# Sixteen modulation slots among a mixer's projections, and two buffers for its decay matrices

**Profiler page.** One profiled execution on the slowest core, in us unless ns is written; L12 is line 12 of the kernel. 1 busy time (PEld: TensorE's weight loads), 2 busy tenths in 40 slices (PEclk: granted clock), 3 DMA queues, 4 the chain that ended last, 5 costly groups with the idle time before them and its releaser, 6 DMA issues.

```text
span 2822.8 us, 39467 instructions
## 1 busy us (share of the span) xinstructions
PE 2684.5 (95%) x14416; PEld 2196.5 (78%) x14416; DVE 1924.3 (68%) x2538; ACT 1517.1 (54%) x2202; POOL 18.1 (1%) x20
## 2 busy tenths in 40 slices
PE   7987899999999899989999999999999999999997
PEld 3843578888755799959999866888888888888886
DVE  2565655553337677575554656699898989989896
ACT  3321442322245544355443435578787877878785
POOL 0000000000000000000000100000000000000000
PEclk9987899999999999999999989999999999999999
DMA  6247422222121244413454221499999989989993
GB/s 255 103 185 293 177 75 90 104 90 101 69 84 57 94 176 176 170 45 135 180 183 176 105 90 60 170 374 354 339 375 351 368 347 367 353 340 375 347 371 136
DMA packets 80644, 581.53 MB, mean 206 GB/s; under 512 B 8848, under 2 KB 10128, under 8 KB 10128
## 3 DMA queue, kind: packets, MB, share of 16 engines
q1 hardware_dynamic: 80528, 579.90, 54.6%
HBM read 578.82 MB, written 1.05 MB: 205 GB/s over the span
## 4 chain that ended last, share of the span: by engine, by line
PE 85%; DVE 8%; ACT 3%; DMA 2%; issue 1%; POOL 0%; SPq 0%; ACTq 0%; DVEq 0%
PE ps L2428 7%; PE ps L2430 7%; PE ps L2429 7%; PE ps L276 7%; PE ps L278 7%; PE ps L277 7%; PE ps L2455 4%; PE ps L2457 4%; PE ps L2456 4%; PE ps L1060 3%; PE ps L1058 3%; PE ps L1059 3%; DMA ring<-in_stream_dram 2%; DVE parts L251 2%; PE ps L381 1%
## 5 line engine op out<-in xcount | busy, mean ns | idle before, releaser
L251 DVE TENSOR_TENSOR parts<-ring,parts 128x1024 fp32r<-128x1024 f32 x294 | 357.6, 1224 | 414.5 <-ACT parts L242 402.1
L242 ACT ACTIVATE parts<-ring 128x1024 fp32r<-128x1024 f32 x294 | 307.7, 1054 | 440.1 <-PE ps L278 207.2
L276 PE MATMUL ps<-parts 128*128 128x256 f32 (+1 forms) x1472 | 474.5, 322 | 8.7 <-DVE arena L1130 5.4
L277 PE MATMUL ps<-parts 128*128 128x256 f32 (+1 forms) x1472 | 470.0, 319 | 0.0
L278 PE MATMUL ps<-parts 128*128 128x256 f32 (+1 forms) x1472 | 469.9, 319 | 0.0
L2653 DVE TENSOR_TENSOR parts<-ring,parts 128x1024 fp32r<-128x1024 f32 x280 | 332.3, 1222 | 11.9 <-ACT parts L2495 0.3
L2495 ACT ACTIVATE parts<-ring 128x1024 fp32r<-128x1024 f32 x280 | 291.9, 1061 | 55.8 <-PE ps L2430 47.3
L276 PEld LDWEIGHTS ps<-parts 128*128 128x128 f32 x1472 | 280.6, 191 | 33.3 <-DVE arena L1130 9.5
L2428 PE MATMUL ps<-parts 128*128 128x512 f32 x752 | 297.0, 395 | 0.5 <-DVE parts L2653 0.5
L277 PEld LDWEIGHTS ps<-parts 128*128 128x128 f32 x1472 | 280.9, 191 | 20.0 <-issue 0.2
L278 PEld LDWEIGHTS ps<-parts 128*128 128x128 f32 x1472 | 280.8, 191 | 19.4
(11 more groups left out here) (409 smaller groups left out, 4771.4 us busy)
## 6 DMA issues: line engine op xcount, KB each, us to landing
ring<-in_stream_dram SPq DMA_DIRECT2D x380, 1024.0 KB, 5.8
h<-in_stream_dram SPq DMA_DIRECT2D x112, 1024.0 KB, 7.1
arena<-in_stream_dram SPq DMA_DIRECT2D x56, 1024.0 KB, 6.9
x<-in_x_dram SPq DMA_DIRECT2D x1, 2048.0 KB, 8.1
tab<-in_table_dram SPq DMA_DIRECT2D x1, 1724.5 KB, 11.2
out_dram<-x SPq DMA_DIRECT2D x1, 1024.0 KB, 4.8
tab<-in_table_dram SPq DMA_DIRECT2D x1, 184.5 KB, 2.9
arena<-in_table_dram SPq DMA_DIRECT2D x1, 144.0 KB, 13.8
```

The lines of the kernel that those rows point to most:

```text
L242: nc.scalar.activation(self.w_lead[:, self.buffer(g)], units(ring[:, n % NS, :])[:, g % UPS], ACT.Copy)\
L251: nc.vector.tensor_tensor(self.w_rest[:, self.buffer(g)], units(ring[:, n % NS, :])[:, g % UPS], self.w_lead[:, self.buffer(g)].bitcast(F3 ...
L276: nc.tensor.matmul(dst, wl[:, k, :], xl, start=(k == 0), stop=False)
L277: nc.tensor.matmul(dst, wl[:, k, :], xr, start=False, stop=False)
```

**Starting point.**

| | before |
|---|---|
| median of three runs | 2816.75 us (2814.24 to 2820.36) |
| the profiled execution's own time | 2824.67 us |
| its span in the trace | 2822.8 us |
| TensorE busy (PE) | 2684.5 us, 95% |
| VectorE busy (DVE) | 1924.3 us, 68% |
| ScalarE busy (ACT) | 1517.1 us, 54% |
| chain of waits, by engine | PE 85%, DVE 8%, ACT 3%, DMA 2% |

**Computes.**

```python
for layer in range(DEPTH):
    mod_l = jnp.split((jax.nn.silu(c) @ ada_w[layer] + ada_b[layer])[:, None, :], 6, axis=-1)
    mod_c = jnp.split(jax.nn.silu(c_ctx) @ ada_w[layer] + ada_b[layer], 6, axis=-1)
    ...

def _ab_project(h, w_in, gate_bias):
    a, g, q, k, v, o, gates = _split_cols(h @ w_in, AB_SIZES)   # 512 512 256 256 512 512 16
    ...

# one direction of one head, in chunks; state (c_mat, n_vec, m)
    log_d = jnp.where(lower, b[..., :, None] - b[..., None, :] + li[..., None, :], -jnp.inf)
    m_row = jnp.maximum(log_inter, jnp.max(log_d, axis=-1))
    s = jnp.einsum('bhid,bhjd->bhij', qj, kj) * jnp.exp(log_d - m_row[..., None])
    ...
    h = num / jnp.maximum(jnp.abs(den), jnp.exp(-m_row))[..., None]

def merge(p, h_seq):
    u = _dwconv(a * jax.nn.sigmoid(g), conv_w, conv_b)
    u = jax.nn.silu(_layer_norm(u, ln_g, ln_b))
    ...
```

**Modification.** The stream's order in the mixer becomes: projection slot 0, then each further projection slot followed by two modulation slots, up to sixteen of these, then the other 24. TensorE multiplies two modulation slots after each first unit of a projection slot, from the second slot on. Each pass then has three modulation slots. The decay matrix has two buffers, one of them in the space of the projection's split inputs, which are no longer needed by then. The next pass's row of gates is made before this pass's values, and its diagonal blocks are masked right after this pass's product of decay and scores; the next head's scores follow the values. The convolution's taps begin among the first projections, 24 of 124, as soon as a block's input is there; those within the passes are spread anew.

```diff
 PLAN = [
-    ("ada_first", 8), ("ab_gates", 1), ("ab", 10), ("ada_later", 40), ("ab_out", 4),
+    ("ada_first", 8), ("ab_gates", 1), ("mixer", 50), ("ab_out", 4),
 ...
+BETWEEN = 16
+MIXER = [("ab", 0)]
+for _n in range(1, 10):
+    MIXER += [("ab", _n)] + [("ada", _m) for _m in range(2 * _n - 2, min(2 * _n, BETWEEN))]
+MIXER += [("ada", _m) for _m in range(BETWEEN, 40)]
 ...
-    EACH = LATER * KD // (2 * HEADS_M)
+    EACH = (LATER * KD - BETWEEN) // (2 * HEADS_M)
 ...
-        dec = dec.rearrange("p (j t) -> p j t", j=4)
+        decs = [a.rearrange("p (j t) -> p j t", j=4) for a in (dec, parts_f[:, 0:4 * NTOK])]
 ...
         # TensorE
+            def between(g):
+                if g % UPS == 0:
+                    eng.wait_ge(slot_read, slot_at("ab", g // UPS) + 1)
+                    for kind, n in MIXER[MIXER.index(("ab", g // UPS)) + 1:MIXER.index(("ab", g // UPS + 1))
+                                         if g // UPS < 9 else 0]:
+                        later_product(pe, n)
 ...
                 C.unit(pe, 8 + n, ps[:, bank, :])
+                between(8 + n)
 ...
+            row(0)
+            scores(0)
             for i in range(2 * HEADS_M):
                 hd, d = i // 2, i % 2
-                if d == 0:
-                    if i:
-                        eng.wait_ge(sem("m_weights_ready"), i)
-                    for j in range(4):
-                        t0 = 0 if j < 2 else T
-                        mm = nc.tensor.matmul(ps[:, j, t0:NTOK], ...)
-                if i:
-                    eng.wait_ge(sem("m_decay_ready"), i)
-                mm = nc.tensor.matmul(ps[:, 4, :], ident[...].to_broadcast([HEADS_M, P]), neg[rr, :], ...)
-                mm.then_inc(sem("m_scores_done"), 1)
-                for n in range(EACH * i, EACH * (i + 1)):
+                for n in range(BETWEEN + EACH * i, BETWEEN + EACH * (i + 1)):
                     later_product(pe, n)
+                if i + 1 < 2 * HEADS_M:
+                    row(i + 1)
 ...
-                        mm = nc.tensor.matmul(ps[:, 5 + t // 2, c:c + V_M + 1], dec[:, j, t * P:(t + 1) * P],
+                        mm = nc.tensor.matmul(ps[:, 5 + t // 2, c:c + V_M + 1], decs[i % 2][:, j, t * P:(t + 1) * P],
 ...
                 mm.then_inc(sem("m_h_done"), 1)
+                if d == 1 and hd + 1 < HEADS_M:
+                    scores(hd + 1)
 ...
         # ScalarE
-                eng.wait_ge(sem("m_scores_done"), i + 1)
-                if i:
-                    eng.wait_ge(sem("m_h_done"), i)
+                dec = decs[i % 2]
+                eng.wait_ge(sem("m_row_done"), i + 1)
+                if i >= 2:
+                    eng.wait_ge(sem("m_h_done"), i - 1)
 ...
         # VectorE
+            for b in range(4):
+                for c in range(2):
+                    C.rest(dve, 2 * b + C.buffers + c)
+                    if b:
+                        taps(4, b)
 ...
-                taps(2 if piece else 5)
-            taps(10)
-            each = -(-len(order) // (4 * HEADS_M))
+                taps(3 if piece else 6)
+            taps(6)
+            each = -(-(4 * TAPS - sum(made)) // (4 * HEADS_M - 3))
 ...
+            diagonal(0)
             for i in range(2 * HEADS_M):
 ...
                 taps(each)
                 eng.wait_ge(sem("m_decay_ready"), i + 1)
+                eng.wait_ge(sem("m_scores_done"), hd + 1)
 ...
                 ins.then_inc(sem("m_weights_ready"), 1)
+                if i + 1 < 2 * HEADS_M:
+                    diagonal(i + 1)
                 taps(each)
```

More of the change, by code:

```diff
@@ L193, in slots_read, with slot_at, ada_read @@
         eng.wait_ge(slot_read, BASE[stage] + n)
+    def slot_at(stage, n):
+        return BASE["mixer"] + MIXER.index(("ab", n)) if stage == "ab" else BASE[stage] + n
+    def ada_read(eng, n):
+        eng.wait_ge(slot_read, BASE["mixer"] + MIXER.index(("ada", n)) + 1)
     def units(slot):
@@ L231, in lead @@
                 return
-            n = BASE[self.stage] + g // UPS
+            n = slot_at(self.stage, g // UPS)
             act.eng.wait_ge(weights_ready[n % NS], 16 * (n // NS + 1))
@@ L265, in unit @@
             if g % UPS == UPS - 1:
-                slots_read(pe.eng, self.stage, g // UPS + 1)
+                pe.eng.wait_ge(slot_read, slot_at(self.stage, g // UPS) + 1)
             else:
-                assert pe.slots.n == BASE[self.stage] + g // UPS
+                assert pe.slots.n == slot_at(self.stage, g // UPS)
                 pe.slots.n += 1
@@ L369, in program @@
     LATER = 2 * 6 * D // WIDE - 1
-    EACH = LATER * KD // (2 * HEADS_M)
+    EACH = (LATER * KD - BETWEEN) // (2 * HEADS_M)
     ROWS = 32 * (GROUPS - 1) + 2
     def ended(i):
-        return [m for m in range(LATER) if EACH * i <= KD * (m + 1) - 1 < EACH * (i + 1)]
+        early = [i] if i < BETWEEN // KD else []
+        return early + [m for m in range(BETWEEN // KD, LATER)
+                        if BETWEEN + EACH * i <= KD * (m + 1) - 1 < BETWEEN + EACH * (i + 1)]
     def ada_product(pe, k, bank):
@@ L429, in later_row_out @@
     def later_row_out(act, m):
-        slots_read(act.eng, "ada_later", KD * (m + 1))
+        ada_read(act.eng, KD * (m + 1) - 1)
         if m >= 2:
@@ L614, in tensor @@
                     C.unit(pe, 2 * b + c, ps[:, 2 * (b % 2) + c, :])
+                    between(2 * b + c)
             for n, bank in enumerate((5, 6, 0, 1)):
@@ L632, in tensor @@
                 mm.then_inc(C.G["product"], 1)
+                between(12 + j)
             eng.wait_ge(sem("m_qk_ready"), 4)
@@ L638, in tensor @@
                 C.unit(pe, 16 + n, ps[:, bank, :])
+                between(16 + n)
             eng.wait_ge(sem("m_v_ready"), 4)
@@ L645, in tensor, with scores @@
             eng.wait_ge(sem("table_ready"), 16)
+            def scores(hd):
+                half = slice(64 * (hd % 2), 64 * (hd % 2) + 64)
+                if hd:
+                    eng.wait_ge(sem("m_weights_ready"), 2 * hd)
+                for j in range(4):
+                    t0 = 0 if j < 2 else T
+                    mm = nc.tensor.matmul(ps[:, j, t0:NTOK], qk[half, 2 + hd // 2, j * P:(j + 1) * P],
+                                          qk[half, hd // 2, t0:NTOK], start=True, stop=True)
+                mm.then_inc(sem("m_scores_done"), 1)
@@ new lines, in row @@
+            def row(i):
+                hd, d = i // 2, i % 2
+                rr = slice(64 * d, 64 * d + HEADS_M)
+                if i:
+                    eng.wait_ge(sem("m_decay_ready"), i)
+                nc.tensor.matmul(ps[:, 4, :], ident[rr, 64 * d + hd:64 * d + hd + 1].to_broadcast([HEADS_M, P]),
+                                 neg[rr, :], start=True, stop=True).then_inc(sem("m_row_done"), 1)
+            eng.wait_ge(sem("m_sig_o_ready"), 4)
+            eng.wait_ge(sem("m_gcol_ready"), 1)
@@ L646, in tensor @@
+            row(0)
+            scores(0)
             for i in range(2 * HEADS_M):
                 hd, d = i // 2, i % 2
[L648 to L652, removed]
-                if d == 0:
-                    if i:
-                        eng.wait_ge(sem("m_weights_ready"), i)
-                    for j in range(4):
-                        t0 = 0 if j < 2 else T
-                        mm = nc.tensor.matmul(ps[:, j, t0:NTOK], qk[half, 2 + hd // 2, j * P:(j + 1) * P],
-                                              qk[half, hd // 2, t0:NTOK], start=True, stop=True)
@@ L661, in tensor @@
-                if i:
-                    eng.wait_ge(sem("m_decay_ready"), i)
-                mm = nc.tensor.matmul(ps[:, 4, :], ident[rr, 64 * d + hd:64 * d + hd + 1].to_broadcast([HEADS_M, P]),
-                                      neg[rr, :], start=True, stop=True)
-                mm.then_inc(sem("m_scores_done"), 1)
-                for n in range(EACH * i, EACH * (i + 1)):
+                for n in range(BETWEEN + EACH * i, BETWEEN + EACH * (i + 1)):
                     later_product(pe, n)
+                if i + 1 < 2 * HEADS_M:
+                    row(i + 1)
@@ L720, in scalar @@
                 C.lead(act, 8 + n + C.buffers)
+                if n == 1:
+                    later_row_out(act, 0)
                 C.done(eng, 8 + n + 1)
@@ L731, in scalar @@
                 C.lead(act, 16 + n + C.buffers)
+                if n == 1:
+                    later_row_out(act, 1)
                 C.done(eng, 16 + n + 1)
@@ L758, in scalar @@
                 for m in ended(i):
-                    later_row_out(act, m)
+                    if m >= BETWEEN // KD:
+                        later_row_out(act, m)
             warm(act, ACT.Sqrt)
@@ L806, in vector, with taps @@
             eng.wait_ge(sem("table_ready"), 16)
[L807 to L814, removed]
-            cw = col("conv_w").rearrange("p (b t) -> p b t", b=4)
[L816 to L821, removed]
+            cw = col("conv_w").rearrange("p (b t) -> p b t", b=4)
+            last, made = [0] * 4, [0] * 4
+            def taps(n, ready=4):
```

(33 more changed lines are left out.)

**Predicted.** It took waits for weight slots from a ring of three to bound the mixer's passes, and TensorE its projections. From 2816.75 us it took 60 off in the passes and added 18 in the projections: about 2775 us, range 2760 to 2795.

**Outcome.** Change in run time: -1.0%.

The changed kernel takes 2786.86 us, median of four runs (2783.8 to 2796.36), against 2816.64 us for the one before in the same session: ratio 0.9896, 95% interval 0.9875 to 0.9916, some 30 us less.

A forecast was written before the change was run, and what follows sets the result against it.

The forecast's parts named there:

- the fetches leave the path: In the mixer's passes: with three slots each, as many as the ring holds, the 6.48 us fetch wait goes away.
- eight periods for the whole stretch: The mixer's eight passes: about 10.5 us each, set by the loop through VectorE and TensorE, 84 us in all.
- the base: The passes' time before, about 144 us, from which 60 less was taken off the whole kernel's 2816.75 us.
- The projections' price: In the projections, where TensorE is full: 15.2 us for sixteen slots plus 3 for units that wait for a slot.
- The feared case: Projections wait some 6 us for nearly every weight slot, at half clock: 60 + 31 us, 2845 us; slower 0.04.
- the exponentials and the mask: In the passes: once behind the values, they would lie under the other direction's work; no size of their own.

**Why the prediction came near, and which of its steps missed.**

The prediction was 2775 us, 42 less than before, with a range of 2760 to 2795. The kernel took 2786.86 us, 30 less: inside the range and the right way, with the gain put too high. It came this near in part by luck, as one of its main steps, that the fetches leave the path of a pass, did not hold.

**The main cause.** The mixer's eight passes, one for each head and direction, waited for weights: each read five modulation slots from a ring of three, so the fourth and fifth could only be fetched once the first two had been read. While a pass makes its scores and the row of gates the ring is full and next to nothing is fetched: in the trace of before DMA was busy 0.07 from 205.0 to 207.7 us, where they ran, and 0.80 from 188.6 to 197.2, where slots were read. Leaving out sixteen of the forty fetches, their products reading a slot that was already there and everything else as before, took 39.2 us off (2780.35 us), the passes going from 140 to 145 us down to 101.7. So it is the waiting for the fetches that the passes lose, not the sixteen products. The change cannot leave fetches out; it moves sixteen of them, with their products, to the projections, which left DMA at 0.30 busy and TensorE full. With this move alone the kernel took 2797.09 us, 22.7 less than before: the passes came to 104.4 us, and the projections paid 15 to 16. That is three quarters of the measured gain.

**The step that failed: the fetches leave the path.** The prediction said that with three slots a pass the fetch of 6.48 us leaves the path, and that a pass is then set by normalising, four taps, the weights and the values, 10.5 us. The mean period is 10.49 us, from the first pass's values at 193.82 to the last one's at 267.22. But the chain that ended last (the profile's series of work, in which each piece released the next) still goes through four fetches, 34.9 us of the passes' 88.5, against 42.8 of 145.3 before, and through VectorE's taps and weights only once. TensorE waited for the weights in one pass (2.43 us) and came to the values just as they were ready in two. In the last two passes, where VectorE had one tap left and then none, the weights were ready 1.9 and 5.9 us before TensorE had done what stands ahead of the values, and yet the periods were 10.49 and 12.27 us. So VectorE's loop set the pace in the first five passes at most, and that the mean is the predicted one is in part luck. With the slots moved and the old order kept, the chain of the longer passes held one fetch, of 9.02 us; in the shorter passes of the changed kernel the fetches in the chain, 7.9 to 9.5 us each, came back. Nor had the 6.48 us been idle time, as TensorE read slots meanwhile: for fetches it stood idle 28.6 us in all eight passes before, and 9.8 after.

**A term too small: eight periods for the whole stretch.** Eight times 10.5 made 84 us, but the first pass's values start 7.9 us after the stretch begins, and the last pass needs 7.2 us from the start of its values to the end of the stretch: 7.9 + 73.4 + 7.2 is the 88.5 that was measured. A loop of N overlapped passes is N-1 periods and one full pass; the term was 4.5 us short.

**The largest miss: the base.** The prediction took the passes' 144 us from a trace of 2824.67 us (its row shows 145) and subtracted from a median of 2816.75. The two traces lie 40.8 us apart, near its 42, as the other terms made up for most of the 4.5 us; the medians lie 29.8 apart, and the 11 us between are the 8.0 by which the traced execution of before was above its median and the 3.1 by which that of after was below. A second trace of the kernel before, of 2819.78 us, has 140.5 us in the passes where the first had 145.3, and the same projections. A saving read from a trace that is 8 us above the median holds part of that excess.

**The projections' price.** Predicted 15.2 us for sixteen slots and 3 for units that wait, 18 together; measured 17.0 (125.9 against 108.9, both from the same point of the projections). Every pair of slots took 1.85 us in the chain, 14.8 for the eight pairs. Units did not wait for slots: TensorE's waits in the projections are the same three as before, 3.3 us in all, and what the other 2 us are was not taken apart. The feared case, in which nearly every slot of the projections is waited for (by its own terms 2848 us, not the 2845 given), did not come: TensorE was busy 123.01 of 125.90 us.

**What the reordering is worth.** The prediction gave it no term of its own: the exponentials and the mask were to lie under other work. Beside the moved slots the reordering (the next row ahead of the values, the mask right behind the weights, scores early, taps begun among the projections) takes the passes from 104.4 to 88.5 us in the traces and the median from 2797.09 to 2786.86; against the kernel before in each one's own session the gains are 22.7 and 29.8, 7 us apart, and the intervals of the two ratios (0.9907 to 0.9943, 0.9875 to 0.9916) just overlap. So its worth in time is some 7 to 10 us and not well known. Without the moved slots the same reordering made the kernel slower than before, 2833.19 us against 2819.8. The reason was isolated: it puts the row behind the wait for the last slots, where the granted clock is 0.50, TensorE's 1.2 GHz; the row took 2.07 us there in six of seven passes and 1.12 elsewhere, and the values behind it 4.2 to 4.7 us in all but one pass. With the row alone put ahead of the slots' products the kernel took 2822.96 us, no different from before (ratio 1.0007, 0.9994 to 1.0020). The Trainium skill, page "TensorE: Matmul & The Clock Gate", section "HAM oscillation — how this bites in real kernels", says that waits for DMA of a few us between short bursts make each burst start at the low clock. The traces here agree with it in part: in that slower kernel the fourth slot's products, right behind a wait of 2.3 to 3.4 us, still ran in 1.06 to 1.08 us in four of eight passes, and it was the fifth slot's, behind a second wait, that took 1.93 or 1.94 us in seven of eight.

**The second home of the decay matrix** brings nothing that these runs can show: with one matrix, ScalarE's exponentials waiting for the values again, the kernel took 2789.29 us (ratio to before 0.9906, 0.9883 to 0.9928, beside 0.9896, 0.9875 to 0.9916 with two). After the values VectorE normalises and does its four taps (2.73 us) before it uses the matrix, and the exponentials, some 2.6 us, fit under that. How much of the reordering's gain is the taps' and how much the row's was not taken apart.

**What to carry to other kernels.**

Where a ring of N slots feeds a loop that reads more than N in one go in each pass, look whether the ring stands full through the rest of the pass and the surplus is fetched in the open. Moving the surplus to a stage whose DMA idles can pay even if the products cost that stage their full time: here they cost 15 to 17 us and the passes lost some 40. When the passes get shorter, look again whether the fetches still fit in them; a period that comes out as predicted does not show that the predicted work sets it. Before reordering a loop, see what will stand right behind its waits: here work moved there ran at the clock that the wait left. Count a loop of overlapped passes as N-1 periods and one whole pass, take a stretch's length from more than one trace before it is subtracted from a median, and let a window begin at a record of the stage, not at a fixed time.

**What the runs showed of the hardware that was not expected.**

Removing waits shortened the work itself: with sixteen fetches fewer the same 548 matmul records of the passes were busy 82.37 us instead of 105.53, the granted clock at 0.95 instead of 0.77. And it was the waiting stage that varied: two executions of one kernel differ by 4.8 us in the passes, 3.2 of it in TensorE's busy time for the same 548 records (105.53 and 102.30 us, clock 0.77 and 0.81), while the 2430 us behind the mixer agree within 2 us. What makes the clock differ between the two is not shown.
